# Encoder layer in split float32: VectorE takes over the per-head tables from GpSimd, and the two norms are scheduled differently

## What was changed

- `form_b` for all heads and `table` run on VectorE, in the slots of chunks 0, 9 and 11 of each head (`table(0)` and the first half of `form_b(1)` in the V stage). GpSimd keeps the rows built from the angles, and then sets a semaphore; it has nothing to do in the head loop.
- `parameters` works out the angles, sines and cosines before the decay's exponential, and the first exponential of `DT` is reduced three chunks into the stream and no longer between the tiles of x.
- The first spread of C by ScalarE stands three chunks later.
- In the first norm ScalarE normalises the second token tile, VectorE the first. The low splits of the first chunks of the feed-forward part stand in other rounds.
- In the second norm ScalarE copies the turned shifts ahead of its own normalisation, takes both square roots first, and TensorE multiplies the tile S by itself into bank 3, four times ahead of the first turn of the shifts and once behind it. S holds the last head's attention weights then, and the result isn't used.

The bodies that left GpSimd are those that VectorE has now, but for the engine and the waits; they are cut here, as are the new semaphores.

```diff
--- before
+++ after
@@ -462,50 +463,8 @@
-            def form_b(f):
...
-            def table(f):
...
             a_rows()
-            for f in range(KS):
-                table(f)
-                if f + 1 < KS:
-                    form_b(f + 1)
+            pool.memset(sq[:, 0, :], 0.0).then_inc(base_ready, 1)
@@ -645,10 +604,10 @@
                     form_c0(0)
                 if c == 24:
                     spread_b(0)
-                if c == 26:
-                    spread_c(0)
                 if c in (27, 28, 29, 30):
                     keep_wb(0, c - 27)
+                if c == 29:
+                    spread_c(0)
                 if c == 28:
                     decay_row(0)
                 if c == 30:
@@ -872,6 +831,14 @@
             load_sqrt(0)
             act.wait_ge(var_ready, 2)
             act.activation(lnm[:, :, 4:5], lnm[:, :, 1:2], ACT.Sqrt, bias=eps1[:, :]).then_inc(sd_ready, 1)
+            def normalise_second(b):
+
+                v = hp[:, 1, b * 512:(b + 1) * 512]
+                act.activation(v, v, ACT.Identity, scale=lnm[:, 1, 2:3], bias=lnm[:, 1, 3:4]).then_inc(norm_second, 1)
+
+            act.wait_ge(ln_step, 2)
+            normalise_second(0)
+            normalise_second(1)
             for g in range(8):
                 t = 2 * g
                 act.wait_ge(hT_psum, g + 1)
@@ -882,6 +849,8 @@
                 act.wait_ge(hT_f32, g + 1)
                 act.wait_ge(hT_odd, g + 1)
                 act.activation(act16[:, 2 * g:2 * g + 2, 0, :], hT[:, g % 2, :, :], ACT.Copy).then_inc(hT_hi, 1)
+                if g < 2:
+                    normalise_second(2 + g)
                 if g == 5:
                     split_hi(0, H_FF + 3)
             for c in range(4, 12):
@@ -937,11 +906,12 @@
             for t in range(TT):
                 act.wait_ge(var_ready, 3 + t)
                 act.activation(lnm[:, t, 4:5], lnm[:, t, 1:2], ACT.Sqrt, bias=eps1[:, :]).then_inc(sd_ready, 1)
+            for t in range(TT):
+                act.wait_ge(ln2_turned, t + 1)
+                act.activation(mrow[0:2, t, :], ps[4][0:2, t * P:(t + 1) * P], ACT.Copy).then_inc(mrow_ready, 1)
                 act.wait_ge(ln_step, 4 + 2 * t)
                 v = hp[:, t, 1536:D]
                 act.activation(v, v, ACT.Identity, scale=lnm[:, t, 2:3], bias=lnm[:, t, 6:7]).then_inc(ln2_norm, 1)
-                act.wait_ge(ln2_turned, t + 1)
-                act.activation(mrow[0:2, t, :], ps[4][0:2, t * P:(t + 1) * P], ACT.Copy).then_inc(mrow_ready, 1)
 
 
         @block.vector
@@ -1031,7 +1001,7 @@
                 stt(SY, SH, 2.0, CH, ALU.mult, ALU.mult)
                 stt(P1, SH, -2.0, SH, ALU.mult, ALU.mult)
                 ts(CY, P1, 1.0, None, ALU.add)
-                dve.tensor_copy(T0, CY).then_inc(angles_ready, 1)
+                dve.tensor_copy(scratch[:, 30, :], CY).then_inc(angles_ready, 1)
 
             pair = lambda i: scratch[:, i:i + 2, :]
             both_ways = lambda v, n: v.rearrange("p (r o) g -> p r o g", o=1).to_broadcast([P, 2, n, GROUPS])
@@ -1111,50 +1081,76 @@
                     dve.wait_ge(c_prod, n + 2)
                     dve.tensor_tensor(hi, hi, mc[:, :], ALU.add).then_inc(c_formed, 1)
 
-            def form_b0(r):
+            def form_b(f, r):
 
                 wide = lambda v: v.rearrange("p (t n m) -> p t n m", n=Q, m=16)
                 lo, hi = (pt[:, 2 * i:2 * i + 2, :].rearrange("p a n -> p (a n)") for i in range(2))
-                br, bi = (bcn[:, 0, 0, i, :, :].rearrange("p t (o n) -> p t o n", o=1).to_broadcast([P, TILES, Q, 16])
+                br, bi = (bcn[:, f % 2, 0, i, :, :].rearrange("p t (o n) -> p t o n", o=1).to_broadcast([P, TILES, Q, 16])
                           for i in range(2))
-                kr, ki = (kp[:, i, :, 0:TILES].rearrange("p j (t o) -> p t j o", o=1)
+                kr, ki = (kp[:, i, :, TILES * f:TILES * f + TILES].rearrange("p j (t o) -> p t j o", o=1)
                           .to_broadcast([P, TILES, Q, 16]) for i in range(2))
                 if r == 0:
-                    dve.wait_ge(bc_staged[0], 16)
+                    dve.wait_ge(bc_staged[f % 2], 16 * (f // 2) + 16)
+                    if f > 0:
+                        dve.wait_ge(tab_ready, 2 * f)
                     dve.tensor_tensor(wide(lo), br, kr, ALU.mult).then_inc(bp_prod, 1)
                     dve.tensor_tensor(wide(hi), bi, ki, ALU.mult).then_inc(bp_prod, 1)
-                    dve.wait_ge(bp_prod, 2)
+                    dve.wait_ge(bp_prod, 4 * f + 2)
                     dve.tensor_tensor(lo, lo, hi, ALU.add).then_inc(b_formed, 1)
                 else:
-                    dve.wait_ge(b_formed, 1)
+                    dve.wait_ge(b_formed, 2 * f + 1)
                     dve.tensor_tensor(wide(hi), br, ki, ALU.mult).then_inc(bp_prod, 1)
                     dve.tensor_tensor(wide(pb[:, :]), bi, kr, ALU.mult).then_inc(bp_prod, 1)
-                    dve.wait_ge(bp_prod, 4)
+                    dve.wait_ge(bp_prod, 4 * f + 4)
                     dve.tensor_tensor(hi, hi, pb[:, :], ALU.subtract).then_inc(b_formed, 1)
 
+            def table(f):
+
+                t = [pt[:, i, :].rearrange("p (t a b) -> p t a b", a=AT, b=BT) for i in range(4)]
+                rows = base[:, TILES * f:TILES * f + TILES, :]
+                a_c, a_s = (rows[:, :, o:o + AT].rearrange("p t (a o) -> p t a o", o=1).to_broadcast([P, TILES, AT, BT])
+                            for o in (O_AC, O_AS))
+                b_c, b_s = (rows[:, :, o:o + BT].rearrange("p t (o b) -> p t o b", o=1).to_broadcast([P, TILES, AT, BT])
+                            for o in (O_BC, O_BS))
+                if f == 0:
+                    dve.wait_ge(base_ready, 1)
+                dve.wait_ge(b_spread, 2 * f + 2)
+                for i, (a, b) in enumerate(((a_c, b_c), (a_s, b_s), (a_s, b_c), (a_c, b_s))):
+                    dve.tensor_tensor(t[i], a, b, ALU.mult).then_inc(tab_prod, 1)
+                dve.wait_ge(tab_prod, 4 * f + 4)
+                if f > 0:
+                    dve.wait_ge(s_ready, 2 * f)
+                half = [pt[:, i, :].rearrange("p (t n) -> p t n", t=TILES) for i in range(4)]
+                dve.tensor_tensor(ef[:, 0, :, NB // 2:NB], half[0], half[1], ALU.subtract).then_inc(tab_ready, 1)
+                dve.tensor_tensor(ef[:, 2, :, NB // 2:NB], half[2], half[3], ALU.add).then_inc(tab_ready, 1)
+
             def parameters(j):
 
                 if j == 3:
+                    dve.wait_ge(par_landed, 16)
+                    reduce_exp(DT)
+                elif j == 4:
                     exp_poly(0)
                     exp_poly(1)
-                elif j == 4:
+                elif j == 5:
                     exp_out(None, DT)
                     tt(X, ARE, DT, ALU.mult)
                     tt(Y, AIM, DT, ALU.mult)
-                elif j == 5:
+                elif j == 6:
+                    angles()
+                elif j == 7:
+                    sines()
+                elif j == 8:
+                    cosines()
+                elif j == 9:
+                    whole_angles()
+                elif j == 10:
                     reduce_exp(X)
-                elif j in (6, 7):
-                    exp_poly(j - 6)
-                elif j == 8:
+                elif j == 11:
+                    exp_poly(0)
+                elif j == 12:
+                    exp_poly(1)
                     exp_out(EM, EX)
-                elif j == 9:
-                    angles()
-                elif j == 10:
-                    sines()
-                elif j == 11:
-                    cosines()
-                elif j == 12:
-                    whole_angles()
                 elif j in (13, 14):
                     gains(j - 13)
                 elif j in (15, 16):
@@ -1170,9 +1166,6 @@
                     b = slice(512 * i, 512 * i + 512)
                     dve.wait_ge(hi_ready if i else half_hi, 1)
                     low(wlo[:, 0, b], raw[:, 0, b], whi[:, 0, b], lo_ready if i else half_lo)
-                    if i == 0:
-                        dve.wait_ge(par_landed, 16)
-                        reduce_exp(DT)
                 elif i in X_TO_W and X_TO_W[i] < 3:
                     split_lo(0, X_TO_W[i])
             for j in range(3, H_V + LAG):
@@ -1186,9 +1179,13 @@
                 split_lo(0, H_V + j)
                 parameters(H_V + j)
                 if j in (5, 6):
-                    form_b0(j - 5)
+                    form_b(0, j - 5)
                 if j in (7, 9):
                     form_c(0, (j - 7) // 2)
+                if j == 12:
+                    table(0)
+                if j == 15:
+                    form_b(1, 0)
                 if j == 8 + LAG:
                     dve.wait_ge(w_used, H_V + 8)
                     for t in range(TT):
@@ -1269,6 +1266,12 @@
                     split_lo(0, H_LOOP + PER_F * f + j)
                     if j == 4 and f > 0:
```

(27 more changed lines are left out.)

## The computation

```python
proj = x @ w_in[l]
q, k, v, u, g_att, g_ssm = jnp.split(proj, splits, axis=-1)
y_att = _neighbourhood_attention(heads(q), heads(k), heads(v), na_rpb[l]) @ w_na_out[l]
# S5, each direction: lam_bar = exp(lam * dt); b_bar = ((lam_bar - 1) / lam) * b
#   state = lam_bar * state + b_bar @ u;  y = Re(c @ state)
y_s = gelu(y_f + y_b + s5_d * u)
y_ssm = (y_s * sigmoid(y_s @ w_glu[l] + b_glu[l])) @ w_s5_out[l]
mix = (g_att * y_att + g_ssm * y_ssm) @ w_out[l]
h = _layer_norm(DEEPNORM_ALPHA * x + mix, ln1_g[l], ln1_b[l])
ff = (silu(h @ w_ffn_gate[l]) * (h @ w_ffn_up[l])) @ w_ffn_down[l]
x = _layer_norm(DEEPNORM_ALPHA * h + ff, ln2_g[l], ln2_b[l])
```

## The kernel as it stood

| | before |
|---|---|
| median of 3 runs | 1429.2 us (1428.08 to 1429.71) |
| the profiled execution | 1427.68 us, span 1425.9 us |
| TensorE busy | 1406.2 us (99%) |
| VectorE busy | 954.2 us (67%) |
| ScalarE busy | 723.2 us (51%) |
| GpSimd busy | 206.3 us (14%) |
| granted TensorE clock, mean of the span | 0.995 |
| share of the chain that ended last: TensorE, VectorE, ScalarE | 92%, 6%, 1% |

### One profiled run, no edit

The page is one execution under the profiler, slowest core; times in us unless marked ns, Lnnn a source line. Parts: engine busy times, 40 slices in busy tenths (PEclk is TensorE's granted clock), DMA queues, the critical chain, the costliest instruction groups (busy, mean ns, idle before and its releaser), DMA issues.

```text
span 1425.9 us, 23440 instructions
## 1 busy us (share of the span) xinstructions
PE 1406.2 (99%) x8974; PEld 1209.0 (85%) x8974; DVE 954.2 (67%) x1226; ACT 723.2 (51%) x1030; POOL 206.3 (14%) x175
## 2 busy tenths in 40 slices
PE   8999999999999999998999999999999999999998
PEld 7878888888888888887888888888888888888885
DVE  7978988898866679756665555555555554545454
ACT  5455665556653885434644544544445443333332
POOL 2674323443200000000022111000000000000001
PEclk9999999999999999999999999999999999999998
DMA  8665555555555677664565656656765566666662
GB/s 290 195 200 160 173 178 167 161 158 177 163 163 156 179 234 266 180 204 133 178 191 182 190 188 191 188 182 190 227 187 186 187 192 192 193 193 193 195 197 92
DMA packets 87840, 265.62 MB, mean 186 GB/s; under 512 B 13778, under 2 KB 22098, under 8 KB 87380
## 3 DMA queue, kind: packets, MB, share of 16 engines
q1 hardware_dynamic: 84228, 261.19, 59.3%
q10 hardware_dynamic: 3536, 3.38, 0.7%
HBM read 259.41 MB, written 5.11 MB: 186 GB/s over the span
## 4 chain that ended last, share of the span: by engine, by line
PE 92%; DVE 6%; ACT 1%; issue 0%; DMA 0%; DVEq 0%; ACTq 0%
PE bank L1553 41%; PE bank L1555 21%; PE bank L1567 8%; PE bank L1569 8%; PE bank L1568 8%; DVE wlo L952 2%; PE bank L1642 2%; PE bank L1611 1%; PE bank L1663 1%; PE bank L1840 1%; PE bank L1624 1%; PE bank L1673 0%; PE bank L1689 0%; DVE scratch L975 0%; DVE act L956 0%
## 5 line engine op out<-in xcount | busy, mean ns | idle before, releaser
L952 DVE TENSOR_TENSOR wlo<-raw,whi 128x1024 fp32r<-128x1024 f32 x463 | 585.3, 1265 | 347.9 <-ACT whi L536 344.1
L536 ACT ACTIVATE whi<-raw 128x1024 fp32r<-128x1024 f32 x463 | 489.6, 1059 | 444.3 <-PE bank L1555 232.2
L1553 PE MATMUL bank<-act,whi 128*128 128x512 f32 x2304 | 585.6, 396 | 4.1 <-DVE act L956 3.0
L1553 PEld LDWEIGHTS bank<-act,whi 128*128 128x128 f32 x2304 | 414.5, 189 | 81.6 <-DVE act L956 4.0
L1555 PEld LDWEIGHTS bank<-act,wlo 128*128 128x128 f32 x2304 | 315.1, 191 | 22.8
L1555 PE MATMUL bank<-act,wlo 128*128 128x256 f32 x2304 | 322.0, 283 | 0.0
L1567 PE MATMUL bank<-whi,mid 128*128 128x512 f32 x352 | 136.9, 389 | 0.0
L1568 PE MATMUL bank<-wlo,mid 128*128 128x512 f32 x352 | 136.9, 389 | 0.0
L1569 PE MATMUL bank<-whi,mid 128*128 128x512 f32 x352 | 136.9, 389 | 0.0
L524 POOL TENSOR_TENSOR hp<-hp,lnrow 128x512 f32<-128x512 f32 x2 | 2.5, 1264 | 540.2 <-ACT hp L942 540.2
L1567 PE MATMUL bank<-whi,act 128*128 128x512 f32 x192 | 76.0, 396 | 2.1 <-DVE wlo L952 2.0
(11 more groups left out here) (180 smaller groups left out, 1273.5 us busy)
## 6 DMA issues: line engine op xcount, KB each, us to landing
raw<-wstream SPq DMA_DIRECT2D x463, 512.0 KB, 3.7
lnrow<-lnrows SPq DMA_DIRECT2D x3, 1024.0 KB, 6.3
xraw<-xT SPq DMA_DIRECT2D x8, 256.0 KB, 5.5
bcn<-bc_rows SPq DMA_DIRECT2D x8, 256.0 KB, 4.0
bm<-bias SPq DMA_DIRECT2D x8, 256.0 KB, 4.0
tb<-lag_dram SPq DMA_DIRECT2D x32, 64.0 KB, 3.7
hp<-xtok SPq DMA_DIRECT2D x4, 512.0 KB, 4.8
out<-hp SPq DMA_DIRECT2D x8, 256.0 KB, 2.3
```

The costliest lines, as they stand in the source:

```text
L536: act.activation(whi[:, c % SPL, :], raw[:, c % RAW, :], ACT.Copy).then_inc(hi_ready, 1)
L952: dve.tensor_tensor(wlo[:, c % SPL, :], raw[:, c % RAW, :], whi[:, c % SPL, :].bitcast(F32), ALU.subtract).then_inc(lo_ready, 1)
L1553: pe.matmul(bank[:, :], whi[:, s, i * P:(i + 1) * P], both, start=start and i == 0, stop=stop and i == kn - 1)
```

## A guess before measuring

TensorE was taken to bound nearly the whole kernel, so only its gaps could shrink: 1.5 + 1.2 + 2.5 = 5.2 us off 1429.2 gave 1424.0 us, range 1420.5 to 1429.5, with 0.77 chance of faster.

## On the chip

About level: a run takes 0.46% less time than it did.

| | before | after |
|---|---|---|
| median of 5 runs each, same chip | 1429.17 us (1428.08 to 1429.71) | 1421.68 us (1420.90 to 1422.39) |
| ratio, 95% interval | | 0.9954 (0.9943 to 0.9965) |
| span of the profiled execution | 1425.9 us | 1419.1 us |
| GpSimd busy | 206.3 us | 80.8 us |
| VectorE busy | 954.2 us | 949.6 us |

The account below looks back on a forecast made before the run.

Parts of the forecast that it names:

- 1.5 us ahead of the head loop: Early stretch, 80 to 120 us: earlier angles and tables off GpSimd win back 1.5 us of TensorE's 2.5 us gap.
- 1.2 us in the first norm: First norm: half of eight normalisations go from VectorE to ScalarE, which has little room; counted as 1.2 us.
- 2.5 us in the second: Tail: 2.3 of 3.6 us from added products filling TensorE's idle stretch, plus 0.2 us from earlier shift copies.
- the slowing: Early stretch: GpSimd's streaming seems to slow VectorE, a chunk's split taking 1529 ns at 60 to 135 us, 1220 ns late.
- the gap of 2.5 us between 80 and 120 us: TensorE busy 37.45 of 40 us there; 1.5 us of the gap was expected back.
- The early angles: Early stretch: angles coming earlier, together with tables leaving GpSimd, were to win back 1.5 us.
- The head loop was a fit: VectorE takes over about 7 us per head, regains 5 to 6; load rises 1 to 2 of 45 us, no gain.
- The feared end near 1432 us: VectorE some 90% full starts splits late, TensorE waits about 1 us in each of seven heads; chance of slower 0.11.
- my 0.2 us: Tail: gain counted for copying the turned shifts earlier, 0.2 us.
- where I had put 2.3 us: Tail: added products fill TensorE's idle stretch, so row products regain 2.3 of 3.6 us lost to the clock.

## Review

### Why the prediction held as a sum, and which steps of it did not

I forecast 1424.0 us, 5.2 us off, from 1.5 us ahead of the head loop, 1.2 us in the first norm and 2.5 us in the second. Measured were 7.5 us off by the medians (1429.17 to 1421.68 us, ratio 0.9954, 0.9943 to 0.9965) and 6.4 us in the repetition on another chip (1427.65 to 1421.24 us). The main cause is not one: of the 6.77 us by which the profiled span shrank, 2.31 us came ahead of weight chunk 6, 1.98 us in the tail, 1.27 us in the first norm and 1.22 us between chunks 14 and 50. The other stretches are equal to 0.01 us. The last three were in the forecast and make 4.5 of the 5.2 us; the first was not. That the sum came so near is in part luck. Two gains to which I gave no term, 2.3 us at the start and 1.7 us from the moved spread of C, stood against 3.6 us of new waits that I had not seen either.

**The start was left out.** I gave no term to the move of five small VectorE steps from between the first two tiles of x to a later chunk. They took 2.6 us there, and TensorE waited 2.48 us in one piece for the second tile. With them moved it is at most 1.1 us. In both traces that have the steps there the clock was granted at 0.50 for 3.4 us from about 11 us on; in the six without them it was so in one. With the clock low in either case chunk 6 started at 26.2 to 26.5 us with the steps and at 25.3 us without, about 1 us; a low clock adds another 0.6 to 1.7 us (25.3 us against 23.65 to 24.7 us). By chunk 50 the two low-clock starts stood further apart, 171.5 us with the steps and 169.7 us without. In time, the steps put back into the changed kernel cost 1.2 us (1422.44 for 1421.24 us, the intervals of the ratios overlap), and their move alone in the kernel before gained 0.5 us (0.9996, 0.9987 to 1.0005), which cannot be told from nothing. So the 2.31 us of the first pair of traces are in part a wait that the move took away and in part a clock that differs between executions. How often either kernel gets the low clock stays open; the mean clocks speak for often with the steps (0.995 in four of five executions with them put back, 0.997 in four of five without, on one chip), but they hold the tail's clock too.

**Ahead of the head loop the sum was near, 1.2 us for 1.5, but its parts were other.** I had the slowing right: GpSimd's operations hold up VectorE's. With the tables put back on GpSimd a VectorE product with both inputs in SBUF took 1500 ns for 686 ns, a split 1589 ns for 1242 ns, and TensorE's waits for low splits came back, 1.1 us in two pieces and 0.5 us. That kernel lost 2.4 us between chunks 14 and 50 and took 1422.82 us (0.9967, 0.9955 to 0.9979). The Trainium skill, SBUF — State Buffer, section "Who interferes with whom", says that the two engines share one pair of SBUF ports under an exclusive lock, and that a `tensor_tensor` with both inputs in SBUF contends with GpSimd's reads. The traces agree with what it says of the inputs: the product of the same size that reads a PSUM bank took 676 to 678 ns wholly beside GpSimd and 682 to 684 ns without it.

What I had wrong was what the gap of 2.5 us between 80 and 120 us was made of. I took it for one of GpSimd's slowing and late tables. Only 0.86 us of it was a late split. For 1.69 us TensorE waited for ScalarE to copy a bank of turned B products, and that copy stood in ScalarE's program behind the first spread of C, which had waited 3.7 us for VectorE. This wait is gone in the changed kernel, and gone as well with the tables back on GpSimd, where the spread still stands three chunks later. So it was not the tables that held it; that the moved spread removed it is read from the order on ScalarE in the traces, as the spread was not moved by itself.

The early angles, which I counted as a gain, brought a loss. They move GpSimd's row building from 45 to 85 us in the trace before to 36 to 70 us, and from 40 to 80 us VectorE was busy 38.5 of 40 us both before and after. VectorE's small steps with two SBUF inputs between 47 and 54 us had GpSimd beside them before as well, but at operations of 128x64 of mostly 0.3 us; now they meet its operations of 128x128 and 128x256, of 0.44 to 0.74 us, and from 35 to 62 us those steps of 128x128 took 600 ns for 323 ns. TensorE now waits 1.67 us ahead of 51 us and 1.89 us ahead of 56 us for a low split, and the stretch from chunk 14 to 20 grew by 4.6 us. The order of the angles was not run by itself, but the balance closes: with early angles, the later spread and the tables on GpSimd, TensorE's new waits of 3.7 us, less 1.7 us of the spread and 0.9 us of fewer late splits, make 1.1 us, and chunk 14 to 50 took 125.6 us for 124.5 before. For the changed kernel the same balance (3.6 us new, 2.6 us of late splits and 1.7 us of the spread gone) gives 0.7 us of the 1.22 us; the other 0.5 us stays open.

**The head loop was a fit, by smaller terms than I had.** I had VectorE give 5 to 6 us per head back and take about 7 us over, so that its load would rise by 1 to 2 us. It got back more, 6.5 us: its C products, six operations of 128x512 per head, took 8.4 us beside GpSimd and take 4.1 us now, and twelve splits take 1219 for 1408 ns. It took over 6.6 us. The durations of its operations come to 41.5 us per head for 41.3 before, and its busy time, which counts overlaps once, to 38.2 for 38.8 of 45 us. The feared end near 1432 us did not come: chunk 50 to 116 takes 246.78 us in all eight traces, with GpSimd at work or idle, because TensorE has no gap there either way.

**The first norm was right, at 1.27 us for 1.2.** With VectorE normalising both token tiles again, and the low splits in their old rounds, the stretch took 59.40 us for 58.14, and the time was 1423.45 us (0.9970, 0.9959 to 0.9980). VectorE, full at 4.00 of 4 us, was the limit, and ScalarE, now at 3.8 to 3.9 of 4 us, is the next one.

**The tail was right in kind and oversized by a fifth, 2.0 for 2.5 us.** The new order of ScalarE gave more than my 0.2 us: at an equal moment of the clock's fall, 12.7 and 12.8 us after the start of chunk 462's split, the tail took 24.21 us in the old order and 23.71 us in the new one without added products, 0.5 us. The rest came from a later fall of the clock: in the first trace of the changed kernel the four later row products took 5.82 us for 7.13, where I had put 2.3 us. The added products do fill TensorE's idle time behind the stream (0.25 us for 2.07), but they do not hold the clock for sure. With them it fell 12.8 to 14.9 us after that split, and the tail took 21.7 to 23.5 us; without them it fell after 12.1 to 12.8 us. The mean of the five tails is 22.56 us, for 24.53 us of the two old ones, 2.0 us. That the products make the fall later is likely from five traces against three, whose ranges meet at 12.8 us, and not shown beyond that. The Trainium skill, TensorE: Matmul & The Clock Gate, section "What's actually happening", says that the monitor of the clock runs freely and does not start with the kernel, so that the moment of a change varies from run to run. The traces agree: the same code with the same waits had the clock fall at 12.8 and at 14.2 us. By time, the kernel without the added products took 1424.13 us (1421.78 to 1424.69), 2.5 us more than the changed one on another chip. Its trace is of one of its three faster executions (1422.49 us); what the tail cost in the five above 1424 us, which had a mean clock of 0.994 to 0.995, no trace shows.

### What to carry to other kernels

Line up two traces by a numbered stream (here the weight chunks): stretches that are the same come out equal to 0.01 us, and the few that are not can be priced one by one, those of opposite sign too. A copy that waits in an engine's program holds up every copy behind it, so read a gap's releaser before giving the gap a cause. Moving an engine's work earlier moves its contention too, so look at how full the other engine is at the new place; and look at every line of a diff that stands in the first few microseconds, where TensorE has no stock of ready work. A change whose gain is in the granted clock is to be judged by several executions, since the tail of one and the same kernel took 22.23 us in one trace and 23.54 us in another.

### What the runs showed of the hardware that I had not expected

- GpSimd more than doubled the time of some VectorE operations, 1779 ns for 686 ns, and left those of the same size with a PSUM input alone (676 to 684 ns). I had sized the slowing by the mean of the splits, 1529 for 1220 ns, which mixes those beside GpSimd, of up to 2314 ns, with those without it.
- Products over two rows did not bring the clock back: in the kernel before TensorE was busy without a break from 1416 to 1422 us with them and stayed at 0.50. With the added 128-row products ahead of them the clock fell all the same, 0 to 2 us later.
- A fall of the clock costs nothing where another engine is the limit: in the norm it fell from 670.0 to 673.4 us in one trace and the stretch took the same 59.40 us as at full clock. Early on it fell from 58.3 to 61.8 us in another, behind waits of TensorE for low splits, and chunk 14 to 50 took 123.21 us for 123.24.
